# Four narrow column groups side by side for the ada matmuls of a two-block model

### What does this kernel compute?

```python
mod[layer] = silu(c_2) @ ada_w_2[layer] + ada_b_2[layer]   # 1024 @ (1024, 6144)
```

### What was edited?

Each row tile k of an ada chunk gets its own 32 columns of the array, and so its own 32 partitions of the bank: the four matmuls of a chunk no longer add into the same rows. The strip `c.silu` is widened so that 32 columns can be cut anywhere. When a part is done, DVE copies the bank to SBUF (`mod_sums_dve`), and one matmul with a 0/1 matrix `fold` (`mod_fold_pe`) adds the four groups into partitions 0 to 31; then the bias is added as before. The part of `phase_stick` works in this way too, from the unsplit chunk, so its 16 high parts on ACT and 16 low parts on DVE go, and the splits of the two chunks that follow (of `w_out_c_2`) move from inside the loop to behind it, on DVE between the copy and the bias. In `phase_recur` the bias moves behind the split of `ya`. Some buffers are shared anew (`c.at`).

```diff
@@ -252,63 +257,34 @@
+GROUP = 32
+
 def mod_chunk(c, pe, part, j):
...
     pe.wait_ge(c.arrived[n % RING], (n // RING + 1) * 16)
     for k in range(CK):
-        mm = pe.matmul(c.bank[part.bank][0:part.count, :],
-                       c.silu[:, h * CK + k, PANELS - 1 - p:PANELS - 1 - p + part.count],
-                       c.raw[:, n % RING, k], start=j == 0 and k == 0,
-                       stop=j == part.chunks - 1 and k == CK - 1, skip_group_check=True)
+        mm = pe.matmul(c.bank[part.bank][k * GROUP:k * GROUP + GROUP, :],
+                       c.silu[:, h * CK + k, PANELS - 1 - p:PANELS - 1 - p + GROUP],
+                       c.raw[:, n % RING, k], start=j == 0,
+                       stop=j == part.chunks - 1, skip_group_check=True)
     mm.then_inc(c.used, 1)
...
-def mod_rows_dve(c, dve, part):
+def mod_sums_dve(c, dve, part):
     dve.wait_ge(c.used, part.W + part.chunks)
-    dve.wait_ge(part.loaded, 16)
-    linked(c, dve, dve.tensor_tensor(part.rows, c.bank[part.bank][0:part.count, :], part.rows, ALU.add))
-    dve.tensor_tensor(part.rows, c.bank[part.bank][LOW_ROW:LOW_ROW + part.count, :], part.rows, ALU.add
-                      ).then_inc(part.done, 1)
+    dve.tensor_copy(part.sums, c.bank[part.bank]).then_inc(c.summed, 1)
+
+def mod_fold_pe(c, pe, part):
+    pe.wait_ge(c.summed, part.number)
+    pe.matmul(c.bank[part.bank][0:GROUP, :], c.fold[:, :], part.sums, start=True, stop=True
+              ).then_inc(c.folded, 1)
...
 def mod_bias_dve(c, dve, part):
-    dve.wait_ge(c.used, part.W + part.chunks)
+    dve.wait_ge(c.folded, part.number)
...
@@ phase_attend
+            mod_fold_pe(c, pe, part)
             pe.wait_ge(c.mixer_turned, 1)
...
+            dve.tensor_reduce(c.fold[:, :], c.ident[:, :].rearrange("p (k j) -> p j k", j=GROUP), AX, ALU.add)
...
                 if u == units:
                     mod_passed(c, dve, c.low_ready, part)
+                    dve.wait_ge(flipped, units - 1)
+                    mod_sums_dve(c, dve, part)
@@ phase_recur
             mod_passed(c, dve, c.low_ready, part)
-            mod_bias_dve(c, dve, part)
+            mod_sums_dve(c, dve, part)
             for n in range(AHEAD):
                 low(c, dve, W + n)
...
+            mod_bias_dve(c, dve, part)
             turn_dve(c, dve, 20, c.bank[0:2], 4, 4)
...
+            mod_fold_pe(c, pe, part)
             pe.wait_ge(yb_ready, 1)
@@ phase_stick
-            pe.wait_ge(silu_split, 2)
             for u in range(units + 2):
                 if u + 1 < units:
                     scores(u + 1)
-                mod_split_pe(c, pe, part, u, silu)
+                mod_chunk(c, pe, part, u)
...
+            mod_fold_pe(c, pe, part)
             pe.wait_ge(part.done, 1)
             pe.wait_ge(kept, units)
             turn_pe(c, pe, 30, o, c.bank[4:8])
...
-                if u < part.chunks:
-                    high(c, act, part.W + AHEAD + u)
+            mod_passed(c, act, c.high_ready, part)
+            for n in range(AHEAD):
+                high(c, act, W + n)
...
-                if u < part.chunks:
-                    low(c, dve, part.W + AHEAD + u)
-                if u == part.chunks + 1:
-                    mod_rows_dve(c, dve, part)
+            mod_passed(c, dve, c.low_ready, part)
+            mod_sums_dve(c, dve, part)
+            for n in range(AHEAD):
+                low(c, dve, W + n)
+            mod_bias_dve(c, dve, part)
             turn_dve(c, dve, 30, c.bank[4:8])
```

More of the change, by code:

```diff
@@ L100, in make @@
     c.vec_step = c.sem("vec_step")
-    c.silu = c.sb("silu_c", [P, KT, 2 * PANELS - 1])
+    c.silu = c.sb("silu_c", [P, KT, PANELS - 1 + GROUP])
+    c.fold = c.sb("fold", [P, GROUP])
+    c.summed = c.sem("mod_summed")
+    c.folded = c.sem("mod_folded")
     c.mod_rows = nc.dram_tensor("mod_rows", [2 * PANELS, COLS], F32).ap()
@@ L237, with __init__ @@
 class ModPart:
-    def __init__(self, c, layer, first, count, bank, rows, name):
+    def __init__(self, c, layer, first, count, bank, rows, sums, name):
         self.layer, self.first, self.count, self.bank = layer, first, count, bank
@@ L245, in __init__ @@
         self.stored = 16 * c.parts
+        self.number = c.parts
+        self.sums = sums
         self.rows = rows
@@ L266, in mod_chunk @@
     mm.then_inc(c.used, 1)
[L272 to L287, removed]
@@ L290, in mod_silu @@
[L290 to L302, removed]
@@ L363, in phase_in @@
     c.rel = c.sb("rel", [P, HB, 384], ctx=c.mix)
-    c.lam_in = c.sb("lam_in", [P, 2, 2, DA], ctx=c.mix)
+    c.at = c.sb("at", [P, 2, 512], ctx=c.mix)
+    c.lam_in = c.at[:, 0, 0:4 * DA].rearrange("p (i j n) -> p i j n", i=2, j=2)
     c.subln = c.sb("subln", [P, 128], ctx=c.mix)
@@ L550, in phase_attend @@
         a = c.sb("a", [P, 2, 2, S], ctx=local)
-        at = c.sb("at", [P, 2, 512], ctx=local)
+        at = c.at
         sq = e[:, :, :, :].rearrange("p a b s -> p a (b s)")
@@ L560, in phase_attend @@
         sig = c.sb("sig_c", [P, KT], ctx=local)
-        part = ModPart(c, 0, 0, FIRST_MOD, 7, at[0:FIRST_MOD, 0, :], "mod0a_")
+        part = ModPart(c, 0, 0, FIRST_MOD, 7, at[0:FIRST_MOD, 0, :], a[:, 0].rearrange("p j s -> p (j s)"), "mod0a_")
         W, after = part.W, part.chunks
@@ L792, in phase_merge @@
         mg = c.o
-        gb = c.sb("gb", [P, TT, COLS], ctx=local)
+        gb = c.at
         norm = c.qka[:, :, :, :].rearrange("p j h s -> p j (h s)")
@@ L812, in phase_merge @@
         c.chunk += after
-        part = ModPart(c, 0, FIRST_MOD, rest, 3, gb[0:rest, 0, :], "mod0b_")
+        part = ModPart(c, 0, FIRST_MOD, rest, 3, gb[0:rest, 0, :], gb[:, 1, :], "mod0b_")
         V = part.W + part.chunks
@@ L1581, in taken_whole @@
         if k < count:
-            return k >= 0 and name == "mod1a"
+            return k >= 0 and name in ("mod1a", "mod1b")
         k -= count
@@ L1763, in phase_recur @@
         mod_rows = c.sb("mod1a_rows", [SCAN_MOD, COLS], ctx=local)
-        part = ModPart(c, 1, 0, SCAN_MOD, 7, mod_rows[:, :], "mod1a_")
+        part = ModPart(c, 1, 0, SCAN_MOD, 7, mod_rows[:, :], kk1[:, 0:2].rearrange("p h s -> p (h s)"), "mod1a_")
         key = c.norm[:, 0, :].rearrange("p (h s) -> p h s", h=HG)
@@ L2281, in phase_stick @@
     edge = c.sem("edge")
-    silu_zero, silu_split = c.sem("silu1b_zero"), c.sem("silu1b_split")
     with ExitStack() as local, nc.Block() as block:
@@ L2289, in phase_stick @@
         at = c.sb("weights_t", [P, 2, 512], ctx=local)
-        silu = mod_silu(c, "silu1b", STICK_MOD, local)
         mod_rows = c.sb("mod1b_rows", [STICK_MOD, COLS], ctx=local)
-        part = ModPart(c, 1, SCAN_MOD, STICK_MOD, 7, mod_rows[:, :], "mod1b_")
+        part = ModPart(c, 1, SCAN_MOD, STICK_MOD, 7, mod_rows[:, :], rest[:, 0].rearrange("p j s -> p (j s)"), "mod1b_")
         def width(u):
@@ L2303, in _ @@
         def _(pool):
-            pool.memset(silu[:, :, :].bitcast(F32), 0.0).then_inc(silu_zero, 1)
             pool.memset(later[:, :, :], 1.0).then_inc(edge, 1)
@@ L2383, in key @@
                                ).then_inc(keyed, 1)
-            mod_silu_act(c, act, silu, STICK_MOD, silu_zero, silu_split)
-            for n in range(AHEAD):
-                high(c, act, part.W + n)
             for u in range(units + 1):
@@ L2421, in keep @@
                 dve.tensor_copy(o[:, u % 2, u // 2 * P:u // 2 * P + P], c.bank[6][:, 0:P]).then_inc(kept, 1)
-            mod_silu_dve(c, dve, silu, STICK_MOD, silu_split)
-            for n in range(AHEAD):
-                low(c, dve, part.W + n)
             for u in range(units + 2):
```

### What does the profiler show before the change?

How to read it: one execution, slowest core, us unless ns; L and a number is a source line. 1 busy time by engine, 2 the same in 40 slices (tenths; PEclk the granted TensorE clock), 3 DMA queues, 4 the chain that set the end, 5 groups by cost and what they waited for, 6 DMA issues and landing times. The chain is left out here.

```text
span 2175.1 us, 26005 instructions
## 1 busy us (share of the span) xinstructions
PE 1956.5 (90%) x10298; PEld 1196.9 (55%) x10299; DVE 819.1 (38%) x1053; ACT 538.2 (25%) x606; POOL 49.4 (2%) x75
## 2 busy tenths in 40 slices
PE   5999776999999999999999995799599979987998
PEld 5853363444444433444434441776499957666887
DVE  5533453122222111222112213556645556765553
ACT  3312240111111101111111101322334433653442
POOL 5000000000000000000000000110000000000000
PEclk9999888899999999999999998899799989998999
DMA  8546444899999999999999998434454534564561
GB/s 284 194 138 209 157 134 166 334 421 422 422 422 422 422 422 422 422 422 422 422 422 422 422 421 344 155 123 154 145 194 155 192 133 148 194 198 150 181 206 59
DMA packets 158569, 603.40 MB, mean 277 GB/s; under 512 B 15824, under 2 KB 16216, under 8 KB 109232
## 3 DMA queue, kind: packets, MB, share of 16 engines
q1 hardware_dynamic: 147744, 587.24, 69.6%
q10 hardware_dynamic: 10224, 13.77, 1.9%
q0 software_dynamic: 544, 1.59, 0.2%
HBM read 601.45 MB, written 1.11 MB: 277 GB/s over the span
## 5 line engine op out<-in xcount | busy, mean ns | idle before, releaser
L1098 PE MATMUL banks<-more,xs 128*64 128x512 f32 x1768 | 405.2, 598 | 26.5 <-DMA more<-in_w_exp_in 26.5
L129 DVE TENSOR_TENSOR wl<-raw,wh 128x2048 fp32r<-128x2048 f32 x142 | 321.7, 2298 | 108.8 <-ACT wh L123 100.2
L123 ACT ACTIVATE wh<-raw 128x2048 fp32r<-128x2048 f32 x142 | 267.2, 1910 | 207.2 <-PE banks L142 124.2
L1098 PEld LDWEIGHTS banks<-more,xs 128*64 128x64 f32 x1768 | 117.2, 136 | 285.7 <-issue 212.1
L1145 DVE COPY hid<-banks 128x512 f32<-128x512 f32 x32 | 22.1, 692 | 632.0 <-PE banks L1098 632.0
L158 PE MATMUL banks<-xth,wh 128*128 128x256 f32 x800 | 227.2, 284 | 10.7 <-DVE xtl L219 10.7
L158 PE MATMUL banks<-xtl,wh 128*128 128x256 f32 x800 | 227.1, 284 | 0.0
L158 PE MATMUL banks<-xth,wl 128*128 128x256 f32 x800 | 226.3, 283 | 0.0
L1109 PE MATMUL banks<-raw,acts 128*64 128x512 f32 x744 | 165.1, 592 | 0.3 <-DMA raw<-in_w_exp_out 0.3
L158 PEld LDWEIGHTS banks<-xth,wh 128*128 128x128 f32 x800 | 152.9, 191 | 12.5 <-DVE xtl L219 12.2
L142 PE MATMUL banks<-wh,xth 128*128 128x512 f32 x352 | 141.8, 403 | 13.3 <-PEq L547 5.9
(11 more groups left out here) (334 smaller groups left out, 2048.5 us busy)
## 6 DMA issues: line engine op xcount, KB each, us to landing
more<-in_w_exp_in SPq DMA_DIRECT2D x221, 1024.0 KB, 23.6
raw<-in_w_exp_out SPq DMA_DIRECT2D x93, 1024.0 KB, 26.5
raw<-in_mlp_w SPq DMA_DIRECT2D x64, 1024.0 KB, 5.6
raw<-in_ada_w SPq DMA_DIRECT2D x48, 1024.0 KB, 5.2
raw<-in_w_exp_in SPq DMA_DIRECT2D x35, 1024.0 KB, 25.2
more<-in_w_exp_out SPq DMA_DIRECT2D x35, 1024.0 KB, 25.8
raw<-in_w_in SPq DMA_DIRECT2D x20, 1024.0 KB, 6.1
raw<-in_w_in_ab SPq DMA_DIRECT2D x14, 1024.0 KB, 6.0
```

Source lines behind the costliest of these rows:

```text
L123: act.activation(c.wh[:, slot], c.raw[:, slot], ACT.Copy).then_inc(c.high_ready, 1)
L129: dve.tensor_tensor(c.wl[:, slot], c.raw[:, slot], c.wh[:, slot].bitcast(F32), ALU.subtract).then_inc(c.low_ready, 1)
L1098: mm = pe.matmul(c.bank[hid_banks(c, par) + pn][half * HALF:half * HALF + HALF, :], c.xs[:, k, :], st.slots[slot][:, at:at + COLS], start= ...
```

### What were the times without the change?

| | |
|---|---|
| runs | 2178.58 us median of 3 (2176.22 to 2181.65) |
| profiled execution | 2176.81 us, span 2175.1 us |
| TensorE busy | 1956.5 us (90%) |
| VectorE busy | 819.1 us (38%) |
| ScalarE busy | 538.2 us (25%) |
| mean granted TensorE clock | 0.954 |

### What was expected?

TensorE was taken to set the time in phase_attend, phase_recur (from the second level) and phase_stick. Gains of 46 + 9 + 14 - 3 = 66 us from 2176.8 give 2110.8; the median lies 1.8 higher, so 2112, range 2098 to 2140.

### What happened to the run time?

Run time went down by 2.4%.

The changed kernel takes 2127.27 us (median of 4 runs, 2120.28 to 2129.69) against 2178.01 us (4 runs, 2176.22 to 2181.65): a ratio of 0.9763, 95% interval 0.9750 to 0.9777. The forecast was 2112, its range 2098 to 2140. The profiled execution is the slowest of the four, 2129.69 us, so the two traces differ by 47.2 us of span and not by 50.7.

What follows compares the result with a forecast made beforehand.

Steps and rivals of the forecast that it cites:

- the likeliest case: Whole kernel: four groups run side by side, 66 us gained, 2112 us, itself spanning 2102 to 2122.
- groups that run two at a time: Rival, all ada chunks: no more than two groups together, a chunk about 1.8 us, 2138 us in all; chance 0.10.
- The price of a chunk: Eight records in four groups take 0.93 us; bounds 1.87 (two at a time) and 3.54 (taking turns).
- the hold-back: By program order, a group's second record holds back the next group: two groups need five steps, 2.2 us.
- phase_attend: 20 chunks, each 2.6 us cheaper, but paced by transfers up to chunk 10: 46 us gained.
- phase_recur: Four levels save 2.6 us each, less 2 for half clock at the first levels: 9 us gained.
- phase_merge: Transposes 2 us earlier, but half clock there and copy and fold at the block's end: 3 us lost.
- phase_stick: 16 chunks cheaper by 1.0 us each, plus 1 at the start, minus 3 for the clock: 14 us gained.
- The clock: Start of phase_stick: the half-clock stretch gets longer because the dense chunks are half as long, minus 3 us.
- the case in which the stage never recovers: Rival, phase_stick: it never leaves half clock, -24 us in place of 14, 2150 us in all; chance 0.08.
- The units: phase_stick: each of 16 chunks falls from 1.93 to 0.93 us, 16 us gained, two units in 7.4 us.
- The end: End of phase_stick: about 6 us lost to copy, low parts and bias, 6 won from dropped waits, so 0.

Runs made afterwards that it cites:

- e4: The changed kernel with a chunk's four row tiles on two groups of 32 columns in place of four; 2144.30 us.
- e2: The changed kernel with phase_stick's first three ada chunks run directly after the scores of unit 0; 2116.84 us.
- e6: The changed kernel in its own order, with the matmuls of phase_stick's chunk 0 issued three times more ahead of it; 2121.01 us.
- e5: The changed kernel with all four row tiles of a chunk in the first group of 32 columns, one after another; 2206.80 us.
- e1: The changed kernel with phase_stick as before the change, sixteen split chunks and no fold there; 2128.57 us.
- e7: The changed kernel with three chunks at phase_stick's head, and its copy, fold and bias moved from the stage's end to where the chunks are done; 2112.05 us.

### Why was the prediction right, and 15 us off?

The mechanism and three of four stages came as forecast. But 2127 is not in the 2102 to 2122 of the likeliest case. The range held it because it reached to 2140 for groups that run two at a time, which chunks of 0.99 us rule out (two groups, in e4, take 2144): that part is luck.

**The price of a chunk.** 0.93 was forecast, 0.99 measured, and with one and two groups the bounds, 3.55 and 1.84: a row of another stage was the right thing to price it by. The Trainium skill (TensorE: Matmul & The Clock Gate, Part 3: Packing small matmuls) gives 2.38 and 3.07 times for three column and four row groups; the runs show 3.55 / 0.99 = 3.6 times for four column groups, and nothing of the hold-back that the prediction worked out from its order rule (five steps, 2.2 us).

**`phase_attend`, right (46, measured 45.0).** The transfers pace chunks 4 to 9 at 2.72 us, where 2.7 was taken; chunk 10 starts at 170.67 and not at 168, of which 1.6 were lost ahead of the stage. Each later unit is 2.5 us shorter. **`phase_recur`, right (9, measured 9.1)**: a level takes 4.77 us, against 4.6 forecast, so 2.5 for three of the four; the first, where half clock was forecast and came, gives 0.9, and the head 0.6. **`phase_merge`, right (-3, measured -3.5)**: the transposes start at 305.13 against 350.23 in the earlier trace rows, so the shift grows by 1.7 to 45.1; but, as forecast, they start at half clock, sixteen in 3.67 us where it was 1.97. At the block's end VectorE's timeline has copy and bias with a wait for the fold between them (the first two rows; the other four are `phase_stick`'s end):

```profile
322.38 0.69 DVE L281 COPY at<-banks 128x512 f32<-128x512 f32 x1 [0.17 <-DVE spill L924]
325.08 0.68 DVE L306 TENSOR_TENSOR at<-banks,at 2x512 f32<-2x512 f32 x1 [2.01 <-PE banks L286]
...
1887.89 0.29 DVE L2401 COPY o<-banks 128x128 f32<-128x128 f32 x1 [3.22 <-PE banks L2320]
1888.09 0.68 DVE L281 COPY one_minus_beta<-banks 128x512 f32<-128x512 f32 x1
1888.69 4.48 DVE L132 TENSOR_TENSOR wl<-raw,wh 128x2048 fp32r<-128x2048 f32 x2
1893.09 0.67 DVE L306 TENSOR_TENSOR mod1b_rows<-banks,mod1b_rows 8x512 f32<-8x512 f32 x1
```

**`phase_stick`, wrong (14, measured -0.1).** Three of its terms were mis-sized, all one way.

- The clock, the step that failed: "I expect that stretch to be longer: minus 3". It grew from 10.2 to 30.6 us. With the clock at 1.00 up to its last units the stage takes 75.1 us (e2) or, by estimate, 73.9 (e6, in its own order) in place of 88.5, so half clock at its start cost it 13 to 15. It had cost before too, some 5 by the prediction's own estimate, so the loss against before is 8 to 10 by that, not 3. The length of the stretch goes with the chunk: 3.3 us with chunks of 3.55 (e5) or 1.84 (e4), 6.7 and 10.2 with split chunks of 1.93 (e1 and before, the same code), 30.6 and 30.7 with chunks of 0.99. These are one or two traces each, and why just so long no run shows. The prediction had the mechanism and the place, and as a rival the case in which the stage never recovers (-24); the truth lay between.
- The units: 16 x 1.0 was forecast, two units take 8.04 us, not 7.4, and gain 9.35 - 8.04 = 1.31, so 0.65 each and 10.5 in all. The chunk itself went from 1.93 to 0.99, but its neighbours became longer: the first mix of an even unit takes 1866.72 - 1865.77 = 0.95 us to the next matmul, where it took 0.83 behind a split chunk, and the last pair of the scores starts 0.42 us ahead of the chunk, where it was 0.25. The four groups are not the reason: with one group (e5) the same scores start 0.42 us ahead of the chunk too (1862.10 and 1862.52). It comes with the chunk that isn't split, and the forecast had no term for it.
- The end: 0 was forecast. From the last mix's start (1885.88) to the transposes it is 7.94 us: copy, two low parts and bias stand in a row on VectorE, as the rows above show from 1888.09 to 1893.76, and at half clock the fold takes 1.92. Before, this way took 3.65 (1939.74 - 1936.09), so 4.3 are lost, and between the mix behind the last chunk and the last mix, where the low parts of the loop are gone, only 2.2 are won (5.70 us in place of 7.94): about -2. Moved out of the way (e7), 4.9 us come back up to the next product, 3.5 of them on the way from the last mix to the first low part of the transposed `o`.

Together 10.5, less 8 to 10, less 2: about the -0.1 measured. With three chunks at its head the stage takes 13.4 us less than before, nearly what the prediction gave it, but by other terms: 10.5 from the units and some 5 from the half clock that it no longer has, less 2 at the end. With the early end too, it takes 75.0 us up to the first product behind its transposes, against 93.4 before (1851.28 to 1944.71), 18.5 less.

The other 5 us between the two traces are spread: 1 in `phase_attend`, 1.6 ahead of the first chunk and 2.6 in `phase_mlp` and `phase_qkv`, where nothing was changed; 1.3 come back at the end. The 1.6 are chance: in the nine traces with the changed code `silu_c` starts anywhere from 142.66 to 145.24 (before: 143.64). The 2.6 are not: from `phase_recur`'s transposes to `phase_stick`'s first scores the changed kernel and the seven runs with two or four groups take 323.5 to 324.1 us, the kernel before and the one with one group 320.9 and 321.0. In the two traces compared, a stretch at half clock there lasts 17.1 us (from 1514.5) where it was 13.7 (from 1560.7), which by estimate makes up to 1.7 of it. The prediction had put all unchanged stages at nothing.

### What carries over to other kernels?

Price work that is to run side by side by whatever in the same trace already runs side by side, and then ask what the time that it frees does to TensorE's clock: a stage of small matmuls can be busy without a gap and still be granted half speed, and the shortened matmuls may have been the dense ones that kept it up. Where a stage starts at half clock, put its dense matmuls together at its head; here that gave 10 us of the 14 that were missing, for about 1 us that the order costs. A reduction at the end of an accumulation (copy, fold, bias) belongs where the sums are done, not where the code ends: here that brought the next work 4.5 us (`phase_merge`) and 4.9 us (`phase_stick`) forward, of which not all reached the kernel's time.

### What was not expected of the hardware?

- A TensorE that the profile shows busy 30.60 of 30.60 us was granted 0.50 (the 1.2 GHz level) throughout, and with 2.7 us of repeated matmuls ahead of the same work it stayed at 1.00. The Trainium skill (TensorE: Matmul & The Clock Gate, Part 1: The HAM clock gate) says that the gate goes by how busy the engine has been of late; the busy share that the profile shows is not that measure, and what is, no run here shows.
- With chunks of 1.84 us and half as many groups at work the clock came back after 3.3 us, with chunks of 0.99 after 30.6: in `phase_stick` the kernel with two groups, its chunks 0.85 us longer, is no slower than with four (87.3 against 88.5 us from the first scores, 1814.75, to the transposes, 1902.0).
- Eight records of 64 columns take 0.94 to 0.95 us to the next matmul behind an unsplit float32 chunk, in one group (e5), two (e4) or four alike, and 0.83 behind a split chunk.
